# Starting the operands of the split products at multiples of 1024 bytes

**Trace summary.** One profiled execution on the slowest core, in us unless ns is written; L12 is line 12 of the kernel. 1 busy time (PEld: TensorE's weight loads), 2 busy tenths in 40 slices (PEclk: granted clock), 3 DMA queues, 4 the chain that ended last, 5 costly groups with the idle time before them and its releaser, 6 DMA issues.

```text
span 1817.2 us, 21975 instructions
## 1 busy us (share of the span) xinstructions
PE 1725.4 (95%) x7992; PEld 1402.7 (77%) x7992; DVE 1325.7 (73%) x1128; ACT 1062.9 (58%) x930; POOL 77.8 (4%) x135
## 2 busy tenths in 40 slices
PE   8978999989988999699999999999999999999998
PEld 5766999877767876678878788788788778788776
DVE  5884666365465646388788788888888888887897
ACT  5443555344454444267666767676676676676675
POOL 0350000000000000160000000000000000000000
PEclk9887999999989999699999999999999999999999
DMA  7002556434323423279899888898898899898896
GB/s 283 24 32 78 174 187 238 161 132 169 129 102 118 166 109 111 70 258 352 336 343 359 330 335 325 346 358 327 346 361 331 331 346 350 322 363 341 320 360 249
DMA packets 67176, 453.08 MB, mean 249 GB/s; under 512 B 8498, under 2 KB 9010, under 8 KB 15795
## 3 DMA queue, kind: packets, MB, share of 16 engines
q1 hardware_dynamic: 65362, 451.61, 66.1%
q10 hardware_dynamic: 1762, 0.77, 0.2%
HBM read 451.30 MB, written 1.05 MB: 249 GB/s over the span
## 4 chain that ended last, share of the span: by engine, by line
PE 85%; DVE 8%; ACT 3%; DMA 2%; issue 1%; ACTq 0%; DVEq 0%; SPq 0%
PE acc L445 25%; PE acc L447 25%; PE acc L446 25%; PE tb L442 4%; DVE sb_w_lo L1134 3%; DVE sb_conv_t L1199 2%; PE tb L713 2%; PE tb L743 2%; PE acc L636 1%; DMA sb_raw<-in_gate_up 1%; ACT sb_w_hi L801 1%; PE tb L660 1%; PE tb L662 0%; PE acc L697 0%; DVE sb_scores L1312 0%
## 5 line engine op out<-in xcount | busy, mean ns | idle before, releaser
L1134 DVE TENSOR_TENSOR sb_w_lo<-sb_raw,sb_w_hi 128x2048 fp32r<-128x2048 f32 x433 | 975.4, 2287 | 182.3 <-ACT sb_w_hi L801 181.8
L801 ACT CAST sb_w_hi<-sb_raw 128x2048 fp32r<-128x2048 f32 x433 | 814.1, 1915 | 219.2 <-PE acc L447 82.2
L445 PE MATMUL acc<-sb_w_hi,sb_xs_hi 128*128 128x512 f32 x896 | 363.5, 406 | 8.0 <-DVE sb_w_lo L1134 5.3
L447 PE MATMUL acc<-sb_w_hi,sb_xs_lo 128*128 128x512 f32 x896 | 354.5, 396 | 0.0
L446 PE MATMUL acc<-sb_w_lo,sb_xs_hi 128*128 128x512 f32 x896 | 354.5, 396 | 0.0
L445 PE MATMUL acc<-sb_w_hi,sb_xt_hi 128*128 128x512 f32 (+1 forms) x672 | 249.3, 371 | 6.7 <-DVE sb_xt_lo L1168 4.3
L447 PE MATMUL acc<-sb_w_hi,sb_xt_lo 128*128 128x512 f32 (+1 forms) x672 | 246.6, 367 | 0.0
L446 PE MATMUL acc<-sb_w_lo,sb_xt_hi 128*128 128x512 f32 (+1 forms) x672 | 246.6, 367 | 0.0
L445 PEld LDWEIGHTS acc<-sb_w_hi,sb_xs_hi 128*128 128x128 f32 x896 | 168.7, 188 | 52.0 <-DVE sb_w_lo L1134 9.7
L447 PEld LDWEIGHTS acc<-sb_w_hi,sb_xs_lo 128*128 128x128 f32 x896 | 168.6, 188 | 40.8
L446 PEld LDWEIGHTS acc<-sb_w_lo,sb_xs_hi 128*128 128x128 f32 x896 | 168.9, 189 | 39.4 <-issue 1.9
(11 more groups left out here) (199 smaller groups left out, 1373.3 us busy)
## 6 DMA issues: line engine op xcount, KB each, us to landing
sb_raw<-in_gate_up SPq DMA_DIRECT2D x226, 1024.0 KB, 6.0
sb_raw<-in_down SPq DMA_DIRECT2D x112, 1024.0 KB, 6.3
sb_raw<-in_fixed SPq DMA_DIRECT2D x63, 1024.0 KB, 4.8
sb_raw<-in_fixed SPq DMA_DIRECT2D x32, 688.0 KB, 4.1
sb_bias_t<-in_bias SPq DMA_DIRECT2D x16, 384.0 KB, 3.2
sb_x<-in_x SPq DMA_DIRECT2D x1, 1024.0 KB, 5.4
out<-sb_x SPq DMA_DIRECT2D x2, 512.0 KB, 2.6
sb_gain_row<-in_ffn_norm ACTq DMA_DIRECT2D x1, 512.0 KB, 3.4
```

What stands on the lines that cost most here:

```text
L445: nc.tensor.matmul(o, hi_x, hi_w, start=start, stop=False)
L447: return nc.tensor.matmul(o, lo_x, hi_w, start=False, stop=stop)
L801: nc.scalar.copy(w_hi[:, s, :], raw[:, s, :]).then_inc(hi_done[s], 1)
L1134: V.tensor_tensor(w_lo[:, s, :], raw[:, s, :], w_hi[:, s, :].bitcast(f32), ALU.subtract).then_inc(lo_done[s], 1)
```

**Starting point.**

| what | value |
|---|---|
| median of three runs | 1819.82 us (1817.57 to 1823.94) |
| profiled execution: time, span | 1819.03 us, 1817.2 us |
| TensorE matmul busy over the span | 95% |
| VectorE, ScalarE busy | 73%, 58% |
| chain that ended last | TensorE 85%, VectorE 8%, ScalarE 3%, DMA 2% |
| from 1000 to 1250 us: TensorE, VectorE, ScalarE busy | 248.66, 212.34, 174.31 us |
| same stretch: granted clock, DMA busy, rate | 1.00, 0.89, 340 GB/s |
| 0 to 350 us: granted clock, DMA busy, rate | 0.94, 0.43, 149 GB/s |
| 350 to 700 us: granted clock, DMA busy, rate | 0.96, 0.35, 128 GB/s |

**Reference program.**

```python
x = x + conv_module(x, ...)                       # 1024 -> 2048 -> 1024, 31 taps
x = x + swiglu(rmsnorm(x, g0), w_gate, w_up, w_down)      # d_ff 2752
ks, vs = shared_kv(x, kv_norm, w_kv, k_norm)
x = x + dilated_attention(x, ..., ks, vs, band_biases)    # 16 heads, 3 groups
h = rmsnorm(x, g1)                                # 256 x 1024
combine = softmax(top2(h @ w_router))             # 8 experts
for e in range(8):                                # d_ff_expert 3584
    y = y + combine[:, e:e + 1] * (silu(h @ w_gate[e]) * (h @ w_up[e])) @ w_down[e]
```

**Change tried.** The common buffers are reordered and padded with 896 bytes per partition at the front and 480 at their end, and in two phases the split operands are declared ahead of the tiles that only other engines read or that are less used. No instruction is added or taken away. Sizes per partition in bytes: `raw`, `w_hi`, `w_lo` 32768 each; `x`, `xt_hi`, `xt_lo`, `h_tok`, `h_t` 8192; `ident` 512, `small` 256, `cols` 1280, `qk_gain` 32, the four `h16` 512 together; `gain_row` 4096, `router` 256, `silu_ff` 2752, `act_ff` 22016, `actt` 22528 each, `xs` 4096 each, `aet` 14336 each.

```diff
+BASE_ROOM = 224
+STAGE_ROOM = 120
...
-        raw = sb("raw", [P, RING, SLAB])
+        room = sb("room", [P, BASE_ROOM])
         w_hi = sb("w_hi", [P, RING, SLAB], f32r)
         w_lo = sb("w_lo", [P, RING, SLAB], f32r)
-        x = sb("x", [P, NB, D])
         xt_hi = sb("xt_hi", [P, KC, SEQ], f32r)
         xt_lo = sb("xt_lo", [P, KC, SEQ], f32r)
+        raw = sb("raw", [P, RING, SLAB])
+        x = sb("x", [P, NB, D])
         ident = sb("ident", [P, P])
...
         ss16, ms16, sd16, rr16 = (sb(f"h16_{i}", [P, 2, 16]) for i in range(4))
+        room = sb("room_2", [P, STAGE_ROOM])
...
             z_b = sb("z_b", [P, NB, D], where=ph)
+            actt_hi = sb("actt_hi", [P, FF_KC, SEQ], f32r, where=ph)
+            actt_lo = sb("actt_lo", [P, FF_KC, SEQ], f32r, where=ph)
             silu_ff = sb("silu_ff", [P, NB, FF_COLS], where=ph)
             act_ff = sb("act_ff", [P, NB, FF], where=ph)
-            actt_hi = sb("actt_hi", [P, FF_KC, SEQ], f32r, where=ph)
-            actt_lo = sb("actt_lo", [P, FF_KC, SEQ], f32r, where=ph)
...
             h_tok = sb("h_tok", [P, NB, D], where=ph)
             h_t = sb("h_t", [P, KC, SEQ], where=ph)
+            xs_hi = sb("xs_hi", [P, KC, P], f32r, where=ph)
+            xs_lo = sb("xs_lo", [P, KC, P], f32r, where=ph)
+            aet_hi = sb("aet_hi", [P, FE_KC, P], f32r, where=ph)
+            aet_lo = sb("aet_lo", [P, FE_KC, P], f32r, where=ph)
+            act_e = sb("act_e", [P, 512], where=ph)
+            silu_e = sb("silu_e", [P, 512], where=ph)
             gain_row = sb("gain_row", [P, D], where=ph)
             router = sb("router", [P, KC, NE], where=ph)
-            xs_hi = sb("xs_hi", [P, KC, P], f32r, where=ph)
-            xs_lo = sb("xs_lo", [P, KC, P], f32r, where=ph)
-            silu_e = sb("silu_e", [P, 512], where=ph)
-            act_e = sb("act_e", [P, 512], where=ph)
-            aet_hi = sb("aet_hi", [P, FE_KC, P], f32r, where=ph)
-            aet_lo = sb("aet_lo", [P, FE_KC, P], f32r, where=ph)
             y_e = sb("y_e", [P, D], where=ph)
```

**Predicted.** TensorE's step from matmul to matmul was taken to bound the stretch where most of the change acts. Savings of 33 us less 2 us taken back for transfers: 1819.8 - 33 + 2, about 1789 us, range 1778 to 1804.

**Effect.** Faster: a run takes 1.5% less time than it did.

| what | before | after |
|---|---|---|
| median of four runs beside each other | 1821.88 us (1817.57 to 1825.2) | 1793.09 us (1790.2 to 1797.72) |
| ratio, 95% interval | | 0.9846 [0.9822, 0.9871] |
| profiled execution: time, span, granted clock | 1819.03 us, 1817.2 us, 0.972 | 1797.72 us, 1795.9 us, 0.971 |
| start of the first product with xs to start of the last high x high product with aet | 774.3 to 1807.0: 1032.7 us | 771.6 to 1785.7: 1014.1 us |
| 1000 to 1250 us: TensorE busy, DMA busy, rate | 248.66 us, 0.89, 340 GB/s | 247.59 us, 0.93, 351 GB/s |

The profiled execution after is the slowest of its four, so the two traces differ by 21.3 us, not by 28.8.

What follows compares the result with a forecast made beforehand.

Steps and rivals of the forecast that it cites:

- What bounds the kernel: Expert stage: TensorE busy 248.7 of 250 us, so the step from matmul start to start counts, not one matmul's duration.
- The price of a bad layout: Split-product matmuls with xs, aet and actt: 0.0067 us each for a stationary start 32 bytes past a multiple of 64.
- 27 + 1.8 us: Savings claimed: 27 us from 4032 expert-stage matmuls at 0.0067 us, 1.8 us from 264 of the dense FFN's down product.
- The rule behind it: Split matmuls: a stationary operand 32 bytes past a multiple of 64 costs 0.0067 us; the moving operand's offset costs nothing.
- only the stationary side pays: Matmuls with 344 columns: moving slices alternate between both offsets and the step stays 0.157 us, so moving offsets cost nothing.
- Transposes and gathers, up to 3.5 us: Expert stage: some 530 of them read stationary tiles also off by 32 bytes; aligning them saves up to 3.5 us.
- Attention, 1 to 2 us: Attention stage: a gain of only 1 to 2 us, as it waits on other engines.
- The share taken back, 2 us: Slab transfers: shorter steps need 372 to 386 GB/s, DMA engines already 89% busy at 340, so 2 us is returned.

**Why the time was predicted right and its rule was not.**

**The main cause.** The kernel became faster because the stationary operands xs, aet and actt now begin at a multiple of 256 bytes from the start of the weight slabs that stream past them. This takes some 0.0055 us off the step from one split matmul with 512 columns to the next: 0.2331 to 0.2276 us with xs and 0.2333 to 0.2272 with aet, 23.2 us over 4032 matmuls, and 1.3 us for actt. Two kernels show it from both sides. The changed kernel with every buffer moved by 32 bytes, which keeps all distances, has the same steps and took 1800.5 us, 0.9883 [0.9834, 0.9932] of before. The changed kernel with only the phase buffers moved on by 128 bytes has steps of 0.2330 with xs and took 1820.6 us, 0.9984 [0.9961, 1.0007] of before. A multiple of 1024 is no part of the cause: the old order with one pad of 224 bytes, slabs, xs and aet all at 128 past a multiple of 1024, took 1798.4 us, 0.9867 [0.9809, 0.9925]. Nor is it another engine in the way: the steps of the matmuls with actt that ran while VectorE, ScalarE and GpSimd stood still went from 0.2332 to 0.2267 us (56 before, 55 after).

**What bounds the kernel: right.** The prediction took the step between matmuls for the limit, and not their printed duration. The expert stage lost 18.6 us (1032.7 to 1014.1), and the shorter step explains it, less some waiting (below).

**The price of a bad layout: right in kind, a little too large.** The prediction read 0.0067 us from twelve or fifteen matmuls of the trace before, for 27 + 1.8 us. Undisturbed twelves did fall by just that, from 2.80 to 2.72 us. Averaged over all unbroken rows it was 0.0055 with xs, 0.0061 with aet and 0.0052 with actt: 24.5 us.

**The rule behind it: wrong.** The failed step reads "only the stationary side pays", namely for a start that is off a multiple of 64 bytes. It explained all steps of the trace before, where the slabs never moved and every slow operand happened to be 32 bytes off. In the old order with 32 bytes of padding ahead of the phase buffers, xs and aet began at multiples of 64 and stayed at 0.2332 and 0.2333 us. With the slabs at 32 past a multiple of 64 and every stationary operand at a multiple of 64, all four were slow, xt included (0.2332), and the kernel took 1836.9 us. What counts is the distance between both operands. The evidence that the prediction used against the moving side was a constant step of 0.157 us at 344 columns, while the slices change their offset. It was a mean over four slices with four distances. Taken apart, the step changes from slice to slice and with the layout: when xt moved 32 bytes against the slabs, the third slice went from 0.1564 to 0.1595 us and the second from 0.1574 to 0.1560, and the mean stayed at 0.157 to 0.158. The forecast survived because multiples of 1024 satisfy both rules.

**Transposes and gathers, up to 3.5 us: nothing came.** The 32 gathers of a job took 3.57 us in the chain before and 3.57 to 3.59 after, four transposes 0.44 us in both. The price of the split products was carried over to instructions of another kind.

**Attention, 1 to 2 us: not seen.** From the first product of queries and keys to the last of probabilities and values it took 228.6 us before and 229.2 after, in the two profiled executions.

**The share taken back, 2 us: right in kind, too small.** The prediction took this back because the transfers might not keep up with the shorter steps. They were busy 0.93 in place of 0.89 of the stretch from 1000 to 1250 us, and TensorE waited for a slab's remainder 4.7 us more (12.3 to 17.0 us). That is what the expert stage is short of the 23.2 us.

**The rest of the 28.8 us.** The prediction came to 30.8 us, and the medians differ by 28.8, but the terms shown add up to some 20: 24.5 less 4.7. The two profiled executions, at granted clocks of 0.972 and 0.971, differ by 21.3 us. A straight line through 28 runs of before, made at other times than these four, falls by 1.4 us for each 0.001 of granted clock. By this estimate before takes 1818 us at 0.971 and 1810 at 0.977. The four runs after lie 15 to 22 us below the line, 20 in the mean. So the closeness of the forecast owes something to luck with the clock: the runs of the changed kernel had 0.971 to 0.977, those 28 runs of before a median of 0.968.

Whether the layout raises the clock or this is chance was not settled. There is a sign of the former. In the four kernels in which the step on actt fell, all 16 runs had 0.971 to 0.977; in before and in the two kernels with only the phase buffers of the change misplaced, where it did not fall, 48 runs had 0.965 to 0.976 with a median of 0.968. The kernel with 32 bytes of padding is one of the four: its quicker step on actt is worth 1.3 us, it stayed slow on xs and aet, and yet it took 1810.2 us, 0.9949 [0.9932, 0.9966] of before, at clocks of 0.974 to 0.976. No run varies this alone.

**How the two reads get in each other's way was not shown.** Which part of the chip joins a weight load to the moving stream was not tried, and no run varied the size of the stationary operand. The Trainium skill, SBUF — State Buffer, section "SBUF: two separate sides", says of the compute engines that only the port pair of VectorE and GpSimd causes contention and that TensorE never waits on another. The traces agree that no other engine is in the way here: with the others idle the step with actt was still 0.2332 us before and 0.2267 after. What they add is that the pace of TensorE depends on where its two operands lie to each other: 0.2276 us with xs at distance 0 and 0.2330 at 128. The Trainium skill, TensorE: Matmul & The Clock Gate, section "Back-to-back issue gap", says that in a stream of weight loads and matmuls the spacing is set by both together; the traces agree, since moving the one against the other by 32 bytes changed the step (0.227 to 0.233 us for xt), and moving both together did not.

**What to carry to other kernels.**

Where matmuls follow one another without a gap, read the step between their starts and compare it between buffers that stream at the same width: a difference of 2.5% in a step of 0.23 us was worth some 1.1% of this kernel at an equal clock. For 512-column products of this type, let the stationary operand begin at a multiple of 256 bytes from the moving one; here one pad of 224 bytes did it, and moving all buffers together changed no step. At 344 columns the good distances were others, so measure at the width in use, and slice by slice, as a mean over slices can hide the effect. Before a rule of alignment is believed, move each operand alone and then all together, since a layout at round numbers satisfies many rules at once.

**What the runs showed of the hardware that was not expected.**

- The step with 512 columns depends on the distance of the two operands modulo 256: 0.2270 to 0.2279 us at 0, 0.2323 to 0.2343 at 32, 64, 96, 128 and 224, and 0.2292 at 192.
- It does not depend on the absolute start: 0.2276 us on xs with all buffers at 0 and with all at 32 past a multiple of 1024.
- It is there when nothing else runs: 0.2332 us before and 0.2267 after with actt, over 23 and 22 matmuls with the other engines idle and no DMA packet under way.
- At 344 columns the step goes with the distance too, in another order: 0.1560 us at 192, 0.1564 at 64, 0.1574 at 160, 0.1595 at 96.
- Granted clocks between 0.965 and 0.976 go with some 15 us in one and the same kernel: the changed kernel with its phase buffers 32 bytes later took 1828.1 us at 0.965 and 1813.4 at 0.976. A difference of half a per cent is read with the clocks beside it.
